# Group norm statistics placed between the attention's query projections

## What was changed

The eight statistics products no longer stand ahead of the query projection. TensorE now issues query tile 0, the four means, tile 1, variance 0, tile 2, variance 1, tile 3, variance 2, then an unrelated product of the conditioning weights (`ada_product`), then variance 3. ScalarE's roots move to the same places between its copies of the query tiles. VectorE's program is unchanged, and no operation is added or removed.

```diff
-            def recurrence_output(l):
+            def group_statistic(l, what, j):
                 c0 = C0s[l]
-                for what in ("mean", "var"):
-                    for j in range(4):
-                        ...
+                pe.wait_ge(to_pe_v, seen(to_pe_v))
+                ring = V_ if what == "mean" else A
+                bank = ring.claim()
+                pe.wait_ge(ring.free, ring.due)
+                src = YA[:, j, c0:T] if what == "mean" else tmpO[j % 2][:, c0:T]
+                last = mm(bank[:, c0:T], blk, src, True, True)
+                last.then_inc(ring.full, 1)
+                ring.done(("gn" + what, l, j))
+
+            def beside_queries(l, i):
+                if i == 0:
+                    for j in range(4):
+                        group_statistic(l, "mean", j)
+                else:
+                    group_statistic(l, "var", i - 1)
...
-                feature_major(w8(arrive(), 512), 4, c0, A, ("qs", l))
+                feature_major(w8(arrive(), 512), 4, c0, A, ("qs", l), beside=lambda i: beside_queries(l, i))
                 release(A)
                 ada_product(l, 5)
+                group_statistic(l, "var", 3)
...
-                recurrence_output(l)
                 attention_inputs(l)
...
-            def recurrence_output(l):
+            def group_root(l, j):
                 c0 = C0s[l]
-                for j in range(4):
-                    ...
-                act.wait_ge(to_act, seen(to_act))
+                bank = A.take()
+                act.wait_ge(A.full, A.taken)
+                if j:
+                    act.wait_ge(to_act, seen(to_act))
+                free(f(RS[:, 0, c0:T], bank[:, c0:T], ACT.Sqrt, bias=cvec[:, 1:2]), ("gnroot", l, j))
...
                     free(f(dst[:, c:T], bank[:, c:T], ACT.Copy))
+                    if 1 <= n < 4:
+                        group_root(l, n - 1)
                     if n in (3, 4, 8):
                         ada_row(l, 5 + (3, 4, 8).index(n))
+                    if n == 3:
+                        group_root(l, 3)
+                    if n == 8:
+                        act.wait_ge(to_act, seen(to_act))
```

More of the change, by code:

```diff
@@ L1352, in recurrence @@
                 stacked_in(slice(0, 64))
-            def recurrence_output(l):
+            def group_root(l, j):
                 c0 = C0s[l]
-                for j in range(4):
-                    bank = A.take()
-                    act.wait_ge(A.full, A.taken)
-                    if j:
-                        act.wait_ge(to_act, seen(to_act))
-                    free(f(RS[:, 0, c0:T], bank[:, c0:T], ACT.Sqrt, bias=cvec[:, 1:2]), ("gnroot", l, j))
-                act.wait_ge(to_act, seen(to_act))
+                bank = A.take()
[3 more added lines that the diff above has]
+                free(f(RS[:, 0, c0:T], bank[:, c0:T], ACT.Sqrt, bias=cvec[:, 1:2]), ("gnroot", l, j))
             def attention_inputs(l):
```

## The program it belongs to

```python
def _rwkv_output(ys, r, v, k_effs, g, lp, dtype):
    y = ys[0] + ys[1]
    mu = jnp.mean(y, axis=-1, keepdims=True)
    var = jnp.mean(jnp.square(y - mu), axis=-1, keepdims=True)
    y = ((y - mu) * lax.rsqrt(var + RWKV_GN_EPS)).reshape(B, T, RWKV_WIDTH)
    y = y * lp['rwkv_lnx_g'] + lp['rwkv_lnx_b']
    ...
    return (y * g).astype(dtype)

pl = _split(h_l @ lp['w_in'], IN_SPLITS)     # pl[0]: 512 columns of queries
q = apply_rope(heads(pl[0], SWA_HEADS), cos, sin)
```

## Baseline

| | before |
|---|---|
| time, median of 3 | 3232.49 us (3231.9 to 3238.21) |
| the profiled execution's own time | 3232.0 us |
| its span | 3230.2 us |
| TensorE (PE) busy | 3067.7 us, 95% |
| VectorE (DVE) busy | 1001.4 us, 31% |
| ScalarE (ACT) busy | 632.2 us, 20% |
| share of PE in the chain that ended last | 93% |
| mean granted TensorE clock | 0.982 |

### One profiled run, no edit

The page is one execution under the profiler, slowest core; times in us unless marked ns, Lnnn a source line. Parts: engine busy times, 40 slices in busy tenths (PEclk is TensorE's granted clock), DMA queues, the critical chain, the costliest instruction groups (busy, mean ns, idle before and its releaser), DMA issues.

```text
span 3230.2 us, 58979 instructions
## 1 busy us (share of the span) xinstructions
PE 3067.7 (95%) x26922; PEld 1605.7 (50%) x26922; DVE 1001.4 (31%) x2109; ACT 632.2 (20%) x1206; POOL 3.9 (0%) x8
## 2 busy tenths in 40 slices
PE   6979999999998999997979999998999999999996
PEld 2458954445443444443468965785333333333332
DVE  2577641444203000004577533433110110110101
ACT  2233310444212000002233312632000000000000
POOL 0000000000000000000000000000000000000000
PEclk9989999999998999999999999998999999999998
DMA  6100033212222333232000053346989989989993
GB/s 241 48 28 4 4 111 131 77 41 72 104 79 77 104 128 89 55 93 82 27 28 4 4 196 104 105 144 244 344 349 410 346 345 407 352 341 408 353 364 155
DMA packets 193037, 532.80 MB, mean 165 GB/s; under 512 B 6032, under 2 KB 79888, under 8 KB 176272
## 3 DMA queue, kind: packets, MB, share of 16 engines
q1 hardware_dynamic: 189968, 519.62, 43.3%
q0 software_dynamic: 1344, 5.24, 0.5%
q10 hardware_dynamic: 1472, 4.10, 0.3%
HBM read 526.85 MB, written 2.10 MB: 164 GB/s over the span
## 4 chain that ended last, share of the span: by engine, by line
PE 93%; DVE 5%; DMA 1%; ACT 1%; issue 1%; DVEq 0%; POOL 0%; ACTq 0%
PE bank L464 81%; PE bank L582 10%; PE bank L890 1%; DMA WR<-in_ada_w 1%; PE bank L1097 1%; DVE HT L1965 1%; DVE ar L1964 1%; DVE RS L1558 0%; DVE RS L1958 0%; DVE WR L1719 0%; ACT AT L1238 0%; DVE WR L1701 0%; ACT RS L1238 0%; ACT ar L1238 0%; DVE RS L1807 0%
## 5 line engine op out<-in xcount | busy, mean ns | idle before, releaser
L464 PE MATMUL bank<-AT,WR 128*128 128x512 f32 (+1 forms) x2368 | 939.4, 552 | 22.2 <-ACT AT L1238 17.4
L464 PEld LDWEIGHTS bank<-AT,WR 128*128 128x128 f32 x2368 | 446.3, 192 | 465.6 <-issue 447.9
L1238 ACT ACTIVATE ar<-bank 128x512 f32<-128x512 f32 (+2 forms) x296 | 156.8, 536 | 1946.9 <-PE bank L464 1798.4
L464 PE MATMUL bank<-WR,ar 128*32 128x512 f32 (+1 forms) x4416 | 447.7, 557 | 0.7 <-DVE ar L2049 0.7
L464 PE MATMUL bank<-ar 128*32 128x512 f32 (+5 forms) x3904 | 417.6, 510 | 5.0 <-ACT ar L1238 2.9
L464 PEld LDWEIGHTS bank<-ar 128*32 128x32 f32 (+3 forms) x3904 | 171.7, 124 | 237.9 <-issue 228.6
L464 PEld LDWEIGHTS bank<-WR,ar 128*32 128x32 f32 x4416 | 140.3, 110 | 280.5 <-issue 279.4
L582 PE MATMUL bank<-WR 64*64 64x64 f32 (+1 forms) x5952 | 199.4, 222 | 10.8 <-DVE WR L1701 8.7
L582 PEld LDWEIGHTS bank<-WR 64*64 64x64 f32 (+1 forms) x5952 | 186.2, 137 | 28.8 <-issue 11.4
L1238 ACT ACTIVATE WR<-bank 128x512 f32<-128x512 f32 (+1 forms) x224 | 129.9, 594 | 287.0 <-PE bank L582 248.4
L464 PE MATMUL bank<-ar,WR 128*128 128x512 f32 x400 | 174.5, 592 | 0.8 <-DVE ar L1972 0.8
(11 more groups left out here) (205 smaller groups left out, 2352.4 us busy)
## 6 DMA issues: line engine op xcount, KB each, us to landing
WR<-in_moe_w_down SPq DMA_DIRECT2D x28, 2048.0 KB, 13.6
WR<-in_ada_w SPq DMA_DIRECT2D x24, 2048.0 KB, 8.5
ar<-in_moe_w_down SPq DMA_DIRECT2D x19, 2048.0 KB, 14.4
WR<-in_w_in SPq DMA_DIRECT2D x18, 2048.0 KB, 8.3
WR<-in_moe_w_up SPq DMA_DIRECT2D x17, 2048.0 KB, 13.1
WR<-in_moe_w_gate SPq DMA_DIRECT2D x16, 2048.0 KB, 13.9
WR<-in_moe_w_up SPq DMA_DIRECT2D x16, 1536.0 KB, 7.2
WR<-in_moe_w_gate SPq DMA_DIRECT2D x15, 1536.0 KB, 7.1
```

What stands on the lines that cost most here:

```text
L464: return pe.matmul(o, lhsT, rhs, start=first, stop=last)
L1238: return act.activation(out, in_, func, **k)
```

## Forecast, written ahead of the run

TensorE was taken to bound the kernel through idle time and clock: 6.5 us of gaps and losses plus 1.7 of slow clock in layer 0, and 4.8 in layer 1, sum to 13.0 us less: 3219.5 us, range 3214 to 3226.

## Measured

The kernel needs nearly the same time, 0.34% less.

The changed kernel takes 3222.68 us (median of 6 runs, 3221.82 to 3228.09), the kernel before 3233.57 us (6 runs, 3231.9 to 3238.21). The ratio is 0.9966 with a 95% interval of 0.9953 to 0.9979: 11 us less, between 6.8 and 15.2 us.

The account below looks back on a forecast made before the run.

Parts of the forecast that it names:

- TensorE bounds, so idle time counts in full: Where the change acts, TensorE idle time and clock count; TensorE stays the bound behind it, so the gain reaches the end.
- The sum of the gaps: Before the first value product: 6.5 us plus 1.7 us of slow clock in layer 0, 4.8 in layer 1, 13.0 together.
- the three waits: TensorE idle before means, variances and first query tile: 0.98, 1.57, 3.13 us in layer 0; 0.98, 1.06, 1.75 in layer 1.
- the losses inside the two groups of products: Means and variances run longer than their matmuls need: 0.8 us lost in layer 0, about 1.0 in layer 1.
- the slow clock: Layer 0, after the last gap: granted clock 0.53 for 3.6 us, costing about 1.7 us.
- The means' wait: TensorE idle before the four means: 0.98 us in each layer, to be saved by the change.
- the third gap: Layer 0, before the first query tile: TensorE idles 3.13 us, as a bank of ring A waits for a root.
- So the roots keep pace, and ring A doesn't fill: VectorE's work per tile fits under TensorE's: 6.15 us against 7.7 in layer 0, 3.6 against 3.9 in layer 1.
- The norm ends some 13 us later, in time for the attention: VectorE finishes the group norm some 13 us later, still under the key and value projections, before the attention needs it.
- The way to the other side, root waits that stop TensorE through ring A, 3245 us: Three root waits per layer ahead of query copies cost 25.8 us against 13.0 saved: 3245 us; chance of slower 0.02.

Follow-up runs that it names:

- the filler: Three more products, result unused, in layer 0 behind the variances, added to the kernel before: 3233.5 us (1 run), against 3234.71 for the kernel before beside it.

## Afterwards

### Why the prediction was right in direction and a little high

The main cause of the 11 us: the group norm's eight statistics products and the roots behind them used to stand between the recurrence and the query projection, and TensorE, which bounds the kernel here, stood idle for them, 5.7 us in layer 0 and 3.9 us in layer 1. Between the query tiles the same products find their operands ready, and the idle time is 0.6 and 0.3 us. The rest of the gain, 3.2 us, is in the busy time: 1.65 us of it is a slow clock that stood behind the longest wait. The stretch from the recurrence's end to the first value product fell from 52.62 to 45.30 us and from 32.50 to 27.93 us, which is 11.89 us together, with the medians 10.9 us apart. Four steps led to the forecast of 13.0 us less (3219.5 us); the measured 3222.68 lies inside its range of 3214 to 3226. Of the 3.2 us between them, 2.1 are a smaller gain, and 1.1 come from the kernel before, whose median of six runs is 3233.57 and not the 3232.49 of the first three. Every stretch below is from one profiled execution.

**TensorE bounds, so idle time counts in full: right.** With the change made in layer 0 alone, the kernel took 3227.32 us against 3235.92 for the kernel before beside it, by the ratio 0.9978 (0.9968 to 0.9987) 7.1 us less, for 7.32 us less in layer 0's stretch. Its trace was 7.02 us ahead 1400 us later and 6.6 us at the end.

**The sum of the gaps: right in what it counted, too high by what came back.** The forecast had 8.2 us for layer 0 and 4.8 us for layer 1, from the three waits, the losses inside the two groups of products and the slow clock. Measured are 7.32 and 4.57 us. The means' wait by itself was confirmed: with the four means put back ahead of the queries each stretch is 1.07 us longer, for a wait of 1.03 us in layer 0, so hardly any of the loss that the forecast put inside the group of means (0.26 us there) was real. Taken together, the 2.5 us forecast in layer 0 for losses inside the groups and the slow clock held: TensorE's busy time in the stretch fell by 2.26 us, and by 2.50 with VectorE's fourth square moved. The slow clock was confirmed too, at 1.65 us against a forecast of 1.7: with three products whose result nobody uses put into the third gap of the old kernel, the 3.6 us behind it ran at a granted clock of 1.00, not 0.53, that is at 2.4 GHz and no longer mostly at 1.2, and the stretch fell from 52.62 to 50.97 us. With the wait for the root taken away by a second slot it was 1.00 too. By the Trainium skill, page "TensorE: Matmul & The Clock Gate", Part 1, "the default state is throttled, and activity releases the throttle"; the traces of the old kernel without and with those three products agree, 0.53 behind 3.13 us of waiting and 1.00 behind 0.56 us.

**"So the roots keep pace, and ring A doesn't fill": this step failed.** The forecast compared VectorE's 6.15 us for a tile with TensorE's 7.7 us from variance to variance, and took each reciprocal to follow its root. In the changed kernel the first reciprocal starts at 452.79 us, 6.8 us after its root. VectorE's order has all four squares ahead of the first reciprocal. The fourth needs the buffer of variance 1, and variance 1 now comes a whole query tile later. The second root and the third are then 4.2 and 2.7 us later than with that square moved. The third still holds a bank of ring A, the three banks between TensorE and ScalarE, when TensorE needs it, and TensorE idles before the key product, 0.63 us in layer 0 and 0.28 in layer 1. With the fourth square put behind the first tile's reciprocal both waits were gone and the stretches were 0.87 and 0.51 us shorter, 44.43 and 27.42 us. They are then 8.19 and 5.08 us shorter than before, against 8.2 and 4.8 forecast. So what the stretches lack of the forecast, 1.1 us, this one wait accounts for, with its 1.4 us. The Trainium skill, page "PSUM — Partial Sum Buffer", section "Engine vs sequencer instructions", says that VectorE's queue is strictly first in, first out. The trace agrees: VectorE idled for 7.03 us before that square, and for 6.05 us of them the reciprocal behind it had its finished root.

**The norm ends some 13 us later, in time for the attention: right in what followed, too low in size.** In layer 0 VectorE ends it 17.7 us later, for the same reason: with the fourth square moved it was 13.1 us. It ends under the value projection, and TensorE's next products are not delayed, but VectorE's idle time there fell from 25.26 to 0.22 us.

**The way to the other side, root waits that stop TensorE through ring A, 3245 us: the mechanism is real, its price was not.** TensorE waits 0.9 us in both layers together, 1.4 us with all that this order on VectorE cost, not 25.8. It shows better in the old order: with a second slot for the root there, TensorE no longer waited before query tile 0, but before tile 3, 0.78 us in layer 0 and 2.03 us in layer 1, because ScalarE copied no query tile until the last reciprocal was done. Layer 1 gained nothing (32.55 against 32.50 us), layer 0 gained 3.97 us, and the whole came to 0.9992 of before (0.9983 to 1.0002). So the change does more than take waits away one by one: it also puts ScalarE's copies ahead of roots and of that last wait. How much of this a second slot with only the last wait moved would bring was not tried; from the two new gaps an estimate is 6.7 of the 11.89 us.

What stays open: the median gain of 10.9 us and the stretches' 11.89 us agree within the interval of 6.8 to 15.2 us, so whether a further 1 us is lost elsewhere can't be told. One place is known where it may be. Some 96 us behind layer 1's stretch the changed kernel's trace loses 1.65 us to a low clock, and so does the trace with the fourth square moved, but none of the five others; whether this comes with the change or by chance one trace of each can't show. The runs of one kernel differ by several us, and part of this is the clock at the start: with 0.94 in the first 60 us of one execution and 0.78 in the other, 4.08 us lay between them at the recurrence's first products, before the change acts.

### What to carry to other kernels

When a short chain across engines (product, subtract, square, product, root, reciprocal) stands between two long runs of products, place its products one by one among the tiles of the next run, and move their readers on the other engines to the same places; one more buffer alone may only shift the wait to the next full ring, as it did here, where a wait for the last reader stood ahead of the copies. Then read the order of every engine in the chain, not only its pace: an instruction that reuses a buffer, placed early, waits for the new, later position and holds back what was ready behind it. Measure such a change by the stretch that holds it, from one product to the same product, since whole spans differ by more for other reasons.

### What the runs showed of the hardware that was not expected

- The mean granted clock of the first 60 us, with the same instructions, was 0.94 in the execution of the kernel before and in those with the means ahead and with layer 0 alone, 0.86 with the filler, 0.80 and 0.81 with the second slot and with the square moved, and 0.78 in the changed kernel's. Between the first and the last 4.08 us lay at the recurrence's first products, over a third of what the change brings.
- Behind layer 1's stretch the changed kernel's profiled execution had a slow piece that the kernel before did not have in its own: clock 0.83 over 10 us, with 8.98 us busy of 10 in both. After, and then before at the same place of the program:

```profile
1980.00:1990.00 10.00, 8.98 (x41) 4.06 (x40) 5.13 (x19) 2.46 (x4) 0.00 (x0) 0.83 0.79 243
```
```profile
1985.50:1995.50 10.00, 8.98 (x49) 4.93 (x48) 5.10 (x18) 2.38 (x4) 0.00 (x0) 1.00 0.78 241
```

The idle gaps there are alike (0.72 and 0.30 us in both timelines), so here equal idle time did not bring an equal clock. Behind the second gap the same 8 and 16 matmuls took 3.19 and 4.17 us after, 1.99 and 3.72 us before. This is 1.65 of the 1.7 us that the trace of after lost behind the stretch. The trace with the square moved lost 1.65 us at the same place (2.73 and 4.63 us), the five others nothing (1.99 and 3.72 us, with the same two gaps). What set it off was not tried.
- Adding work made a stretch shorter: three unused products, 2.58 us of TensorE time, in a wait of 3.13 us took 1.65 us off it.
